# A hybrid decoder layer on one core: router tables in bf16 parts, two router products moved up, and copies, clears, a table load and a split reordered

## The edit

Tables: `slot_is`, `row_at` and `gate_at` become bf16. The row number is written as two parts, the row within its token tile and 128 times the tile, and a gate as three bf16 parts; each product then has two or three times the columns, and a sum over the parts follows on VectorE. New constants (`tilef`, `rowp`, `gwh`, `left`) are set in the scale step of token tile 0.

Order: the logits of token tile 0 come between the turnings of tiles 1 and 2, those of tile 1 between the turnings of 2 and 3. The five copies of x2 to `acc_scratch` are issued after `xh` of expert 0; the pad clears of `xh`, `xl`, `ah` on GpSimd come behind the first gather, and VectorE waits for the first of them before it splits weights, two tiles early where there were three. A one-column sigmoid runs after the first weight tile of expert 1. `x_lo(1)` comes inside the activation of expert 0, ahead of its last step. The path for experts with over 96 tokens gets an fp32 table of its own (left out below).

```diff
@@ -124,7 +124,7 @@
                 steps += {0: [("square", 0)], 1: [("square", 1), ("scale", 0)], 2: [("square", 2), ("scale", 1), ("hfturn", 0)],
-                          3: [("square", 3), ("scale", 2), ("hfturn", 1), ("hfturn", 2), ("scale", 3), ("hfturn", 3)]}[c]
+                          3: [("square", 3), ("scale", 2), ("hfturn", 1), ("logits", 0), ("hfturn", 2), ("logits", 1), ("scale", 3), ("hfturn", 3)]}[c]
     return tiles, number, steps
@@ -292,9 +292,13 @@
         dumpf = keep[:, COLS + 48:COLS + 49]
-        slot_is = sb("slot_is", [P, NT * TOPK, BLK], F32, 146)
-        gate_at = sb("gate_at", [P, NT * TOPK, E], F32, 152)
-        row_at = sb("row_at", [P, NT * TOPK, E], F32, 138)
+        tilef, rowp = rt[:, 1300:1300 + NT * TOPK], rt[:, 1320:1320 + NT * TOPK]
+        found, left = rcols(1340, E)[0:BLK], rt[:, 1380:1380 + NT * TOPK]
+        gwh = sb("gwh", [P, 3, NT * TOPK], BF16, 192.5)
+        slot_is = sb("slot_is", [P, NT * TOPK, BLK], BF16, 146)
+        slot_all = sb("slot_all", [P, NT * TOPK, BLK], F32, 146)
+        gate_at = sb("gate_at", [P, NT * TOPK, 3, E], BF16, 149)
+        row_at = sb("row_at", [P, NT * TOPK, 2, E], BF16, 138)
         emptyf, dumpf_at = rcols(1000, E)[0:BLK], rcols(1040, E)[0:BLK]
...
@@ -418,7 +424,7 @@
         PER = GU + DN
-        EARLY = NT - 1
+        EARLY = 2
         AHEAD = BUFS - 1
@@ -554,9 +560,6 @@
                 hi_split(0, n)
-            for t in range(NT):
-                act.dma_start(acc_d[t * P:(t + 1) * P, :], x2[:, t, :]).then_inc(acc_in, 16)
-            act.dma_start(acc_d[SEQ:SEQ + BLK, :], x2[0:BLK, 0, :]).then_inc(acc_in, 16)
 
@@ -601,8 +604,14 @@
                             x_hi(0)
+                            for t in range(NT):
+                                act.dma_start(acc_d[t * P:(t + 1) * P, :], x2[:, t, :]).then_inc(acc_in, 16)
+                            act.dma_start(acc_d[SEQ:SEQ + BLK, :], x2[0:BLK, 0, :]).then_inc(acc_in, 16)
                     for n in range(AHEAD):
                         hi_split(1, n)
+                        if n == 0:
+                            act.wait_ge(gates_summed, 1)
+                            act.activation(gsum[:, 0:1], gneg[:, 0:1], ACT.Sigmoid)
                     sig(0)
@@ -639,16 +648,7 @@
 
-        def routing_pe(pe):
-            pe.wait_ge(wr_in, 16)
-
-            def logits(t):
-                pe.wait_ge(hfT_act, t + 1)
-                for k in range(KD):
-                    mm = pe.matmul(ps[:, LOGIT + t // 2 * 2, t % 2 * E:(t % 2 + 1) * E], hfT[:, k, t * P:(t + 1) * P], wr[:, k, :],
-                                   start=(k == 0), stop=(k == KD - 1))
-                mm.then_inc(logit_done, 1)
-
+        def routing_pe(pe, logits):
             def positions(h):
@@ -660,12 +660,11 @@
                 for x_ in range(h * 2 * TOPK, (h + 1) * 2 * TOPK):
-                    mm = pe.matmul(ps[0:BLK, LOGIT, 2 * E:3 * E], slot_is[:, x_, :], row_at[:, x_, :],
+                    mm = pe.matmul(ps[0:BLK, LOGIT, 2 * E:4 * E], slot_is[:, x_, :], row_at[:, x_, :, :],
                                    start=(x_ == 0), stop=(x_ == NT * TOPK - 1))
 
-            for t in range(NT - 1):
-                logits(t)
+            logits(2)
             positions(0)
@@ -678,7 +677,7 @@
                 for x_ in range(NT * TOPK):
-                    mm = pe.matmul(ps[0:BLK, 4, 0:E], slot_is[:, x_, :], gate_at[:, x_, :], start=(x_ == 0), stop=(x_ == NT * TOPK - 1))
+                    mm = pe.matmul(ps[0:BLK, 4, 0:3 * E], slot_is[:, x_, :], gate_at[:, x_, :, :], start=(x_ == 0), stop=(x_ == NT * TOPK - 1))
                 mm.then_inc(gslot_summed, 1)
@@ -728,7 +727,7 @@
                 if isinstance(e, int) and e == 0:
-                    pe.wait_ge(pads, 4)
+                    pe.wait_ge(al_pad, 1)
                     pe.wait_ge(gslot_ready, 1)
...
@@ -820,7 +819,8 @@
                     dve.tensor_reduce(mskb[:, two, :], hot.rearrange("p (t k) e -> p t e k", k=TOPK), AX.X, ALU.add).then_inc(msk_ready, 1)
-                dve.tensor_tensor(row_at[:, eight, :], hot, rowf[:, eight].unsqueeze(2).broadcast_to([P, 2 * TOPK, E]), ALU.mult)
+                for q, part in enumerate((rowp, tilef)):
+                    dve.tensor_tensor(row_at[:, eight, q, :], hot, part[:, eight].unsqueeze(2).broadcast_to([P, 2 * TOPK, E]), ALU.mult)
                 dve.wait_ge(pos_done, h + 1)
@@ -829,7 +829,7 @@
             dve.wait_ge(slots_done, 2)
-            found = ps[0:BLK, LOGIT, 2 * E:3 * E]
+            link(dve.tensor_reduce(found, ps[0:BLK, LOGIT, 2 * E:4 * E].rearrange("p (q e) -> p e q", q=2), AX.X, ALU.add))
             dve.tensor_scalar(dumpf_at, found, 0.5, dumpf[0:BLK], ALU.is_lt, ALU.mult)
@@ -838,23 +838,32 @@
             dve.tensor_copy(most[:, 0:1], junk[:, 0:1]).then_inc(most_ready, 1)
+            dve.wait_ge(pads, 1)
             for n in range(EARLY):
                 dve.wait_ge(gexp_done, 1)
-                link(dve.reciprocal(grec, gsum))
+                dve.reciprocal(grec, gsum).then_inc(gates_summed, 1)
+                dve.wait_ge(gates_summed, 1)
                 for t in range(NT):
                 link(i_)
-                i_ = dve.tensor_tensor(gate_at[:, :, :], oneh, gw.rearrange("p t k -> p (t k)").unsqueeze(2).broadcast_to([P, NT * TOPK, E]), ALU.mult)
+                flat = gw.rearrange("p t k -> p (t k)")
+                link(dve.tensor_copy(gwh[:, 0, :], flat))
+                link(dve.tensor_tensor(left, flat, gwh[:, 0, :], ALU.subtract))
+                link(dve.tensor_copy(gwh[:, 1, :], left))
+                link(dve.tensor_tensor(left, left, gwh[:, 1, :], ALU.subtract))
+                link(dve.tensor_copy(gwh[:, 2, :], left))
+                for q in range(3):
+                    i_ = dve.tensor_tensor(gate_at[:, :, q, :], oneh, gwh[:, q, :].unsqueeze(2).broadcast_to([P, NT * TOPK, E]), ALU.mult)
                 i_.then_inc(gate_ready, 1)
                 dve.wait_ge(gate_ready, 1)
-                dve.memset(al[:, :, BLK:P].bitcast(F32), 0.0).then_inc(pads, 1)
+                dve.memset(al[:, :, BLK:P].bitcast(F32), 0.0).then_inc(al_pad, 1)
 
                 dve.wait_ge(gslot_summed, 1)
-                dve.tensor_copy(gslot[:, 0:E], ps[0:BLK, 4, 0:E]).then_inc(gslot_ready, 1)
+                dve.tensor_reduce(gslot[:, 0:E], ps[0:BLK, 4, 0:3 * E].rearrange("p (q e) -> p e q", q=3), AX.X, ALU.add).then_inc(gslot_ready, 1)
 
@@ -878,6 +887,8 @@
                 dve.scalar_tensor_tensor(lc2, ps[0:BLK, 0:2, :], LIMIT, lc2, ALU.min, ALU.mult).then_inc(gu_free, 1)
+                if isinstance(e, int) and e == 0:
+                    x_lo(1)
                 dve.wait_ge(gu_free, 2 * e + 2)
@@ -899,7 +910,6 @@
                     activate(0)
-                    x_lo(1)
                     save_gate_slots()
...
@@ -959,8 +969,6 @@
             pool.wait_ge(logit_done, NT)
-            for part in (xh, xl, ah):
-                pool.memset(part[:, :, BLK:P].bitcast(F32), 0.0).then_inc(pads, 1)
             pool.wait_ge(tok_ready, 1)
@@ -983,6 +991,8 @@
             gather(0, xg_in)
+            for part in (xh, xl, ah):
+                pool.memset(part[:, :, BLK:P].bitcast(F32), 0.0).then_inc(pads, 1)
             pool.wait_ge(acc_in, 16 * (NT + 1))
@@ -1191,6 +1201,14 @@
             pe.wait_ge(made_dve, 1)
+
+            def logits(t):
+                pe.wait_ge(hfT_act, t + 1)
+                for k in range(KD):
+                    mm = pe.matmul(ps[:, LOGIT + t // 2 * 2, t % 2 * E:(t % 2 + 1) * E], hfT[:, k, t * P:(t + 1) * P], wr[:, k, :],
+                                   start=(k == 0), stop=(k == KD - 1))
+                mm.then_inc(logit_done, 1)
+
             for step in STEPS:
@@ -1251,6 +1269,11 @@
                     mm.then_inc(hf_turned, 1)
+                elif kind == "logits":
+                    t, = x
+                    if t == 0:
+                        pe.wait_ge(wr_in, 16)
+                    logits(t)
                 elif kind == "mscore":
...
@@ -1471,6 +1494,11 @@
                         link(dve.tensor_scalar(dumpf, rows[:, NT * TOPK:NT * TOPK + 1], 1.0, None, ALU.add))
+                        for u in range(NT):
+                            dve.memset(tilef[:, u * TOPK:(u + 1) * TOPK], float(u * P))
+                        dve.memset(gwh[:, :, :], 0.0)
+                        link(dve.memset(left, 0.0))
+                        link(dve.tensor_tensor(rowp, rowf, tilef, ALU.subtract))
                     dve.wait_ge(squared2, t + 1)
```

More of the change, by code:

```diff
@@ L397, in build @@
         e_used = sem("e_used")
+        al_pad = sem("al_pad")
         parts_out, pads, bgu_in, bdn_in = sem("parts_out"), sem("pads"), sem("bgu_in"), sem("bdn_in")
@@ L404, in build @@
         dn_free, y_out = sem("dn_free"), sem("y_out")
+        gates_summed = sem("gates_summed")
         gate_ready, tables_ready, more_choice, more_slots, more_gate, more_gslots = (
@@ L766, in routing_pe @@
```

(8 more changed lines are left out.)

## The program it belongs to

```python
x = x + merged @ w_o                      # x2 in the kernel
hf = rms_norm(x, ffn_norm_g).reshape(b * s, d)
logits = hf @ w_router + b_router         # (512, 32)
top_val, top_idx = lax.top_k(logits, 4)
gate = softmax(top_val)
# per expert e, for the rows of hf that chose it:
gu = xb @ w_gate_up[e] + b_gate_up[e]     # (rows, 2048)
g, lin = split(gu, 2); g = min(g, 7); lin = clip(lin, -7, 7)
act = g * sigmoid(1.702 * g) * (lin + 1)
y = act @ w_down[e] + b_down[e]           # (rows, 1024)
out = x + sum over the 4 chosen experts of gate * y
```

## Where the time went without the edit

| what | value |
|---|---|
| median of 3 runs | 1774.63 us |
| the profiled execution, its own time | 1775.94 us |
| its span in the trace | 1773.8 us |
| TensorE matmul busy | 1696.8 us, 96% |
| VectorE busy | 1320.6 us, 74% |
| ScalarE busy | 1073.8 us, 61% |
| GpSimd busy | 204.2 us, 12% |
| mean granted TensorE clock | 0.974 |
| chain that ended last: TensorE, VectorE, ScalarE | 90%, 4%, 3% |

### Profiler output for the unedited kernel

How to read it: one execution, slowest core, us unless ns; L and a number is a source line. 1 busy time by engine, 2 the same in 40 slices (tenths; PEclk the granted TensorE clock), 3 DMA queues, 4 the chain that set the end, 5 groups by cost and what they waited for, 6 DMA issues and landing times.

```text
span 1773.8 us, 22623 instructions
## 1 busy us (share of the span) xinstructions
PE 1696.8 (96%) x7846; PEld 1367.2 (77%) x7846; DVE 1320.6 (74%) x1022; ACT 1073.8 (61%) x965; POOL 204.2 (12%) x190
## 2 busy tenths in 40 slices
PE   6999999999999699999999999999999999999995
PEld 5767766667888578888888888888888888888884
DVE  5772533435344579989998999899899989998993
ACT  6543224433232357777777776877677777777772
POOL 3300000000000101111112111211121111111110
PEclk9999998999999589999999999999999999999997
DMA  7323121012232669999999999999999999999993
GB/s 258 109 71 119 48 71 48 24 48 89 101 138 79 228 258 334 381 386 359 389 383 372 370 379 392 359 384 386 383 369 375 388 379 370 383 381 380 369 382 106
DMA packets 104872, 480.35 MB, mean 271 GB/s; under 512 B 10320, under 2 KB 10912, under 8 KB 72032
## 3 DMA queue, kind: packets, MB, share of 16 engines
q1 hardware_dynamic: 94864, 450.46, 66.6%
q0 software_dynamic: 8704, 24.75, 6.2%
q10 hardware_dynamic: 1264, 4.59, 0.7%
HBM read 466.58 MB, written 19.86 MB: 274 GB/s over the span
## 4 chain that ended last, share of the span: by engine, by line
PE 90%; DVE 4%; ACT 3%; issue 1%; DMA 0%; POOL 0%; POOLq 0%; ACTq 0%; DVEq 0%
PE ps L719 40%; PE ps L1231 20%; PE ps L740 20%; PE ps L1290 1%; PE ps L689 1%; PE ps L696 1%; PE ps L1302 1%; PE ps L1313 1%; PE ps L648 1%; PE ps L707 1%; PE ps L702 1%; PE ps L1242 1%; DVE wl L1369 1%; DMA xg<-hf_scratch,now 0%; PE ps L1261 0%
## 5 line engine op out<-in xcount | busy, mean ns | idle before, releaser
L802 DVE TENSOR_TENSOR el<-ring,eh 128x2048 fp32r<-128x2048 f32 x384 | 860.2, 2283 | 100.6 <-ACT eh L547 100.6
L547 ACT ACTIVATE eh<-ring 128x2048 fp32r<-128x2048 f32 x384 | 728.4, 1916 | 158.4 <-PE ps L719 109.1
L719 PE MATMUL ps<-eh,xh 128*128 128x512 f32 x1024 | 279.5, 395 | 3.0 <-DVE xl L862 3.0
L719 PE MATMUL ps<-el,xh 128*128 128x512 f32 x1024 | 275.4, 391 | 0.0
L719 PE MATMUL ps<-eh,xl 128*128 128x512 f32 x1024 | 274.5, 390 | 0.0
L719 PEld LDWEIGHTS ps<-eh,xh 128*128 128x128 f32 x1024 | 190.7, 189 | 48.8 <-DVE el L802 5.7
L719 PEld LDWEIGHTS ps<-el,xh 128*128 128x128 f32 x1024 | 193.4, 189 | 40.5
L719 PEld LDWEIGHTS ps<-eh,xl 128*128 128x128 f32 x1024 | 193.0, 189 | 40.3
L740 PE MATMUL ps<-eh,ah 128*128 128x512 f32 x512 | 161.9, 398 | 0.0
L1369 DVE TENSOR_TENSOR wl<-ring,wh 128x2048 fp32r<-128x2048 f32 x40 | 92.9, 2323 | 92.0 <-ACT wh L1080 92.0
L1231 PE MATMUL ps<-hh,wh 128*128 128x512 f32 x384 | 159.3, 415 | 0.0
(11 more groups left out here) (261 smaller groups left out, 1826.0 us busy)
## 6 DMA issues: line engine op xcount, KB each, us to landing
ring<-in_w_gate_up_dram SPq DMA_DIRECT2D x256, 1024.0 KB, 9.0
ring<-in_w_down_dram SPq DMA_DIRECT2D x128, 1024.0 KB, 8.6
ring<-in_w_in_dram SPq DMA_DIRECT2D x26, 1024.0 KB, 5.1
ring<-in_w_mem_kv_dram SPq DMA_DIRECT2D x4, 1024.0 KB, 6.9
ring<-in_w_o_dram SPq DMA_DIRECT2D x4, 1024.0 KB, 4.9
xm<-in_x_dram SPq DMA_DIRECT2D x4, 512.0 KB, 10.5
ring<-in_w_br_sb_dram SPq DMA_DIRECT2D x2, 1024.0 KB, 5.0
ring<-in_w_br_conv_dram SPq DMA_DIRECT2D x2, 1024.0 KB, 5.1
```

The lines of the kernel that those rows point to most:

```text
L547: act.activation(eh[:, n % BUFS, :], ring[:, slot_of(e, n), :], ACT.Copy).then_inc(w_hi, 1)
L719: mm = pe.matmul(ps[:, n, :], x_[:, k, :], w_[:, k % BUFS, 512 * n:512 * n + 512], start=False, stop=(k == GU - 1 and z_ == 2))
L802: dve.tensor_tensor(el[:, n % BUFS, :], ring[:, slot_of(e, n), :], eh[:, n % BUFS, :].bitcast(F32), ALU.subtract).then_inc(w_lo, 1)
```

## Expected

After the router products one serial chain (slot products, gather, turning, first expert) was taken to bound the kernel. 5.7 - 0.7 + 1.4 + 0.4 + 2.5 + 1.2 = 10.5 us, less 0.8: 9.7 us, 1764.9 us, range 1760.5 to 1769.5.

## On the chip

New time over old: 0.9962, so close to no change.

| | before | changed |
|---|---|---|
| median of 9 runs | 1774.26 us | 1765.45 us |
| lowest to highest | 1771.42 to 1777.84 us | 1761.72 to 1772.50 us |
| ratio of changed to before, 95% interval | | 0.9962 [0.9944, 0.9980] |
| span of the profiled execution | 1773.8 us | 1763.5 us |
| mean granted TensorE clock of it | 0.974 | 0.979 |

The two medians lie 8.8 us apart and the two profiled spans 10.3 us, but 3.5 us of the latter are older than the change: the first turning of the normalised tiles starts at 574.58 us before and at 571.04 us after, although everything ahead of it is the same but for a few small VectorE operations which only cost time.

The account below looks back on a forecast made before the run.

Parts of the forecast that it names:

- The products of token tiles 0 and 1 leave the chain: Router, before expert 0: two products of 3.45 us leave the serial chain, last turning delayed about 1.2 us; 5.7 us won.
- Constants on VectorE: Ahead of the first turning: six small VectorE operations and a link for the new table constants, 0.7 us lost.
- bf16 tables and the clears moved: Before the first gather: bf16 slot products net 1.4 us won; pad clears no longer beside VectorE's choice of experts, 0.4 us.
- The first gather: Ahead of expert 0: without neighbouring x2 copies and released weight loads, gather falls from 7.94 to 5.4 us, 2.5 us won.
- The tokens of expert 1 split ahead of the last activation step: At expert 1: the rest of its tokens is split earlier, which the early sigmoid table allows; 1.2 us won.
- a danger to weights: First experts: held-back subtractions, moved copies and slower gate tables starve them, stall some 14 us, 1779 us; chance of slower 0.03.
- 0.8 us kept back for VectorE's extra work: Behind the start of expert 0: third weight subtraction and longer gate work on VectorE, 0.8 us taken off the gain.

## Afterwards

### Why the prediction held, and where it missed

The main cause of the measured 6.7 us (ratio 0.9962 [0.9944, 0.9980]) is the order of the router products. Moved alone in the kernel before it made the kernel 3.9 us faster (0.9978 [0.9964, 0.9992]); undone in the changed kernel it left 0.9992 [0.9979, 1.0005], a loss of 5.3 us. In the traces all the rest together shortened the path from the last router product to expert 0 by 5.4 us and gave 2.8 us of that back between the first matmuls of expert 0 and expert 1.

Step by step, with trace times of the kernel before and the changed one:

- *The products of token tiles 0 and 1 leave the chain, 5.7 us, with 1.2 us put in for a later last turning.* Mechanism right, size off. Tile 0 ran in 1.87 us in a wait. The product of tile 1 took 3.54 us at a granted clock of 0.50 (1.97 us at 1.00 in another trace), and the last turning ended 2.7 us later than before (13.3 against 10.5 us after the first turning began). With the clock falling at about the same place (8 to 9 us after the first turning) the stretch from the first turning to the last product lost 4.1 us, 24.14 to 20.06. In other executions of kernels with this order the clock fell later, and the stretch took 14.55 to 19.15 us.
- *Constants on VectorE, 0.7 us lost.* From the x2 addition to the scale they cost 0.43 us (1.80 to 2.23).
- *bf16 tables and the clears moved, 1.4 and 0.4 us won.* From the last product to the list of tokens 8.62 to 6.59 us, so 2.0. Of this, 0.45 us is a gap that VectorE had in its choice of experts while GpSimd cleared, and has no longer. GpSimd then needed 0.5 us more before its first instruction, which was not foreseen and whose cause is open. The prediction priced only this first use of the tables: with fp32 tables in the changed kernel the time was 3.9 us higher by the ratios (0.9984 against 0.9962, intervals that overlap a little), since the gate products too (5.01 us in fp32, 1.49 in bf16, both at the low clock) had come onto the path ahead of expert 1.
- *The first gather, GpSimd's indirect DMA of the rows of expert 0, from 7.94 to 5.4 us.* It fell to 4.06. The reason was half right: with the copies of x2 back ahead of it, it took 4.25 us; with VectorE's subtractions let loose beside it, 7.89 us. The subtractions, with the weight loads they release, were the cause; the copies were worth 0.2 us, and in the kernel before they had landed when the gather was issued (no packet from 608 to 610 us). The Trainium skill, "SBUF — State Buffer", section "Who interferes with whom", says that a VectorE instruction with two SBUF inputs contends with a GpSimd instruction that reads SBUF, and the trace agrees for the copy of 96 indices: 0.18 us alone, 2.06 us beside a subtraction. The page takes it, as an inference, that such a subtraction leaves the making of descriptors alone; here the indirect DMA's instruction, which takes its row numbers from SBUF, took 1.08 us alone, 2.21 us beside a subtraction, and 2.39 us beside one while the queues were empty, and the measurement decides for this kernel.
- *The tokens of expert 1 split ahead of the last activation step, 1.2 us won.* This is the step that failed, and in the changed kernel it gave nothing: expert 0 to 1 grew from 30.18 to 32.97 us. The copies of x2, now issued behind `xh` at 605 us, queued beside the weight loads (399 GB/s) and landed at 625.4 us, and GpSimd waited for all of them before the second gather, which then took 10.3 us. TensorE idled 4.76 us. The prediction had the moved copies only as a danger to weights, and passed over the wait that stands ahead of the second gather. The split itself was sized well: in the changed kernel with that wait moved to the first scatter, with the copies issued early, and with the subtractions let loose, expert 1 began 5.07, 5.08 and 5.07 us after the last matmul of expert 0, against 6.24 us before and 8.02 us in the changed kernel. (The early sigmoid was never tried alone.)
- *0.8 us kept back for VectorE's extra work.* VectorE caught up in time, and no weight tile was late. The first matmuls of expert 0 ran longer at the low clock instead: its eight tiles took 24.9 us where they took 23.9.

The gains put in the sum came to 10.5 us and 9.7 after the reserve; the ratio measures 6.7. Expert 1 fell 4.0 us short (2.8 lost where 1.2 was to be won) and the two products 1.6 us; the gather made good 1.4 us of it, and the unused reserve and smaller terms the rest. That the predicted 1764.9 us lies so near the median of 1765.45 us is partly luck: the medians lie 8.8 us apart where the ratio gives 6.7, and within one kernel the time moves with the mean granted clock, from 1761.72 us at 0.981 to 1772.50 us at 0.972 in the changed one. The forecast of the direction and its range held; the size of the gain was too large by 3.0 us, from terms that missed on both sides.

### What to carry to other kernels

When a transfer is moved off one critical wait, look for the next instruction that waits for its semaphore: a wait placed early in a queue out of habit (here ahead of a gather that does not read the data) turns a late transfer into a new stall, and it belongs at the first real use. Small products that depend on early tiles should stand in the waits between the late ones (here the product of tile 0 took 1.87 us in a wait, where three of them had taken 10.08 us on the chain at the low clock), and what they push back behind them has to be priced too. Keep VectorE's large two-input operations away from the few microseconds in which GpSimd starts an indirect DMA that all else waits for.

### What the runs showed of the hardware

The fall of TensorE's granted clock from its upper level (2.4 GHz, 1.00 in the rows) to its lower one (1.2 GHz, 0.50) did not come at a fixed place in the work. The same router products, in kernels that agree up to there, met it about 8 us after the first turning in one trace (the changed kernel) and about 15 us in another (the one with the second gather not held), and a product of 1.97 us at 1.00 took 3.54 us at 0.50; this alone moved the stretch by 5.5 us. The Trainium skill, "TensorE: Matmul & The Clock Gate", section "What's actually happening", says that the gate's observation is free-running against the kernel, so that the point of change varies. The traces agree that it varies, over 6.7 us here; no run shows that this is the reason. In the two traces in which all router products came after the last turning the clock fell early (8.0 and 8.6 us after the first turning), and in the six with the new order it fell early in one (8.1), a little later in two (9.1 and 9.7), and late in three (13.8 to 14.7). Whether that order itself helps to hold the clock stays open: two traces are too few. Nor do the other runs settle it: the mean granted clock averages 0.974 over the runs with the old order and 0.975 to 0.978 in the kernels with the new one, but 4.1 us less at the low clock alone lift that mean by about 0.001 (an estimate from the stretch times and the mean clock above).

An indirect DMA of 96 rows had no fixed price. Without a subtraction of weights beside its instruction it took 4.1 to 4.3 us in quiet queues and 9.7 us as the second gather beside the copies and weight loads (384 GB/s until it landed). Issued late, while VectorE subtracted, the second gather took 10.3 to 10.6 us in the three kernels that were held by the copies until TensorE ran dry. Yet in the changed kernel the third gather took 4.6 us at 401 GB/s, so full queues do not say by themselves how long a gather takes.
